# First weight slabs of each stage land in the idle attention-bias memory

**Trace summary.** The page is one execution under the profiler, slowest core; times in us unless marked ns, Lnnn a source line. Parts: engine busy times, 40 slices in busy tenths (PEclk is TensorE's granted clock), DMA queues, the critical chain, the costliest instruction groups (busy, mean ns, idle before and its releaser), DMA issues.

```text
span 2215.9 us, 31481 instructions
## 1 busy us (share of the span) xinstructions
PE 2163.5 (98%) x11274; PEld 1788.2 (81%) x11274; DVE 1188.5 (54%) x1927; ACT 916.2 (41%) x1506; POOL 169.0 (8%) x198
## 2 busy tenths in 40 slices
PE   7999999999999999999998999999999998999998
PEld 6778888887988888888875788888888778888887
DVE  4556555535365555544696456555446556555534
ACT  3545333434334433433545444333334544333332
POOL 2320000000000000000244300000001310000000
PEclk9999999999999999999999999999999999999999
DMA  7113333333323333333321033333333121333331
GB/s 258 51 60 100 97 100 96 102 97 105 125 85 96 95 95 96 101 107 102 116 82 33 1 105 104 97 99 97 103 114 106 49 95 58 95 95 95 113 96 57
DMA packets 58149, 209.35 MB, mean 94 GB/s; under 512 B 6688, under 2 KB 8912, under 8 KB 57680
## 3 DMA queue, kind: packets, MB, share of 16 engines
q1 hardware_dynamic: 54320, 189.84, 28.1%
q10 hardware_dynamic: 3744, 18.35, 2.3%
HBM read 206.05 MB, written 4.22 MB: 95 GB/s over the span
## 4 chain that ended last, share of the span: by engine, by line
PE 63%; ACT 3%; DVE 2%; issue 1%; DMA 1%; POOL 0%; POOLq 0%; DVEq 0%; ACTq 0%; SPq 0%
PE ps L1277 16%; PE ps L1225 12%; PE ps L1227 11%; PE ps L1226 11%; PE ps L1351 2%; PE ps L1239 1%; PE ps L1237 1%; PE ps L1238 1%; PE ps L1265 1%; ACT act L605 1%; DMA g_pre<-gains 1%; PE ps L1463 1%; PE ps L1475 1%; PE ps L1417 1%; PE ps L1488 0%
## 5 line engine op out<-in xcount | busy, mean ns | idle before, releaser
L1225 PE MATMUL ps<-h_hi,w_hi 128*128 128x512 f32 x1552 | 609.1, 392 | 0.0
L1227 PE MATMUL ps<-h_hi,w_lo 128*128 128x512 f32 x1552 | 604.6, 390 | 0.0
L1226 PE MATMUL ps<-h_lo,w_hi 128*128 128x512 f32 x1552 | 604.5, 389 | 0.0
L1177 DVE SCALAR_TENSOR_TENSOR work<-ps,conv_sb,work 128x511 f32<-128x511 f32 (+1 forms) x352 | 247.5, 745 | 437.3 <-ACT work L766 437.1
L1225 PEld LDWEIGHTS ps<-h_hi,w_hi 128*128 128x128 f32 x1552 | 291.7, 188 | 74.2 <-issue 11.5
L766 ACT ACTIVATE work<-ps,conv_sb 128x512 f32<-128x512 f32 x176 | 137.2, 779 | 516.5 <-PE ps L1227 487.3
L1227 PEld LDWEIGHTS ps<-h_hi,w_lo 128*128 128x128 f32 x1552 | 291.6, 188 | 61.4
L1226 PEld LDWEIGHTS ps<-h_lo,w_hi 128*128 128x128 f32 x1552 | 291.7, 188 | 59.2
L834 DVE TENSOR_TENSOR w_lo<-raw,w_hi 128x1024 fp32r<-128x1024 f32 x208 | 253.9, 1221 | 8.8
L486 ACT ACTIVATE w_hi<-raw 128x1024 fp32r<-128x1024 f32 x208 | 217.6, 1046 | 0.0
L831 DVE TENSOR_TENSOR w_lo<-raw,w_hi 128x1024 fp32r<-128x1024 f32 x96 | 120.0, 1256 | 133.2 <-ACT w_hi L484 131.9
(11 more groups left out here) (191 smaller groups left out, 2861.9 us busy)
## 6 DMA issues: line engine op xcount, KB each, us to landing
raw<-slabs SPq DMA_DIRECT2D x352, 512.0 KB, 3.6
bias<-bias_dram ACTq DMA_DIRECT2D x3, 2048.0 KB, 9.2
g_post<-gains ACTq DMA_DIRECT2D x8, 512.0 KB, 4.1
g_pre<-gains ACTq DMA_DIRECT2D x7, 512.0 KB, 5.1
x<-x_in SPq DMA_DIRECT2D x4, 512.0 KB, 6.3
bias_dram<-bias_rows SPq DMA_DIRECT2D x1, 2048.0 KB, 12.0
out<-x ACTq DMA_DIRECT2D x4, 512.0 KB, 2.6
g_pre<-gains SPq DMA_DIRECT2D x1, 512.0 KB, 6.5
```

Of the source, the lines that this page charges most:

```text
L1177: ve.scalar_tensor_tensor(y, ps[:, 2 * par + e, 0:SEQ - sh], conv_sb[:, L, t, tap:tap + 1], y, ALU.mult, ALU.add).then_inc(done, 1)
L1225: pe.matmul(ps[:, bank, :], hi, h_hi[:, k, :], start=k == 0, stop=False)
L1226: pe.matmul(ps[:, bank, :], hi, h_lo[:, k, :], start=False, stop=False)
L1227: last = pe.matmul(ps[:, bank, :], lo, h_hi[:, k, :], start=False, stop=k == KT - 1)
```

**Timings so far.**

| | before |
|---|---|
| time, median of 3 runs | 2215.73 us (2215.14 to 2216.36) |
| the profiled execution's own time | 2217.6 us |
| its span | 2215.9 us |
| TensorE busy | 2163.5 us (98%) |
| VectorE busy | 1188.5 us (54%) |
| ScalarE busy | 916.2 us (41%) |
| GpSimd busy | 169.0 us (8%) |
| granted TensorE clock, mean | 0.993 |
| slab loads | 352 of 512 KB, median 3.6 us from issue to landing |

**Computes.**

```python
for i in range(DEPTH):                      # 4 layers
    h = rms_norm(x, pre_mix)
    kind = i % 3
    if kind == 0:                           # layers 0 and 3
        m = swa_sink_attention(h, *mixers[i], rel_bias)
    elif kind == 1:                         # layer 1
        m = chunked_gmlp(h, *mixers[i])
    else:                                   # layer 2
        m = dsa_attention(h, *mixers[i], rel_bias)
    x = x + rms_norm(m, post_mix)
    x = x + rms_norm(conv_ffn(rms_norm(x, pre_ffn), *ffns[i]), post_ffn)
# conv_ffn: h = x @ w_up; causal depthwise conv of width 3; (silu(gate) * val) @ w_down
```

**Patch.** The early slabs no longer pass through `raw`. SyncE loads them into four places of the `bias` memory (`early_raw`), with semaphores of their own, as soon as the last use of the bias there is over; the ring's counts skip them (`made`). All four are split before the norms start, and the splitting of the fourth inside the norms goes away. In `down` the last four activation parts come before the last two ring splits, and the early splits stand in two pairs, each ahead of one of these. Behind attention the early splits stand ahead of the four last ring splits. The table load for the square root is last. The gain `g_pre` of the norm behind attention is loaded before or during the attention instead of behind it.

```diff
+        EARLY_TILES = {}
+        for L, (b, kind) in enumerate(zip(BASE, KINDS)):
+            out_end = b + IN_SLABS[kind] + OUT_SLABS
+            EARLY_TILES[out_end] = (0, 8) if kind == 2 else (8, 16)
+            if L + 1 < DEPTH:
+                EARLY_TILES[out_end + UP_SLABS + FFT] = (0, 16)
+        early_raw = bias.rearrange("p h s -> p (h s)").rearrange("p (j d) -> p j d", j=EARLY)
+        def passed(c):
+            return sum(n <= c for n in EARLY_TILES)
+        def made(c):
+            return c + 1 - EARLY * passed(c)
...
 # SyncE
-            with sp.Fori(1, SLABS // RAW) as i:
-                for r in range(RAW):
-                    sp.wait_ge(lo_made, RAW * i + (r - RAW + 1))
-                    sp.dma_start(raw[:, r, :], slabs[RAW * i + r]).then_inc(raw_in[r], 16)
+            def ring(c, i=0):
+                sp.wait_ge(lo_made, 4 * i + (made(c) - RAW))
+                sp.dma_start(raw[:, c % RAW, :], slabs[4 * i + c]).then_inc(raw_in[c % RAW], 16)
+            def early_slabs(n):
+                sets = passed(n) - 1
+                if sets:
+                    sp.wait_ge(early_lo, EARLY * sets)
+                for j in range(EARLY):
+                    sp.dma_start(early_raw[:, j, :], slabs[n + j]).then_inc(early_in[j], 16)
+            for L, kind in enumerate(KINDS):
+                n1 = BASE[L] + IN_SLABS[kind] + OUT_SLABS
+                n2 = n1 + UP_SLABS + FFT
+                if kind == 1:
+                    ring_slabs(BASE[L] + EARLY, n1 - RAW)
+                    early_slabs(n1)
+                    ring_slabs(n1 - RAW, n1)
+                else:
+                    ring_slabs(BASE[L] + EARLY, n1)
+                    if kind == 0:
+                        sp.wait_ge(sw_added, 2 * DOUBLES * (ATT[L] // 2 + 1))
+                    else:
+                        sp.wait_ge(at_added, 2 * DOUBLES)
+                    early_slabs(n1)
+                if L + 1 < DEPTH:
+                    ring_slabs(n1 + EARLY, n2 - RAW)
+                    early_slabs(n2)
+                    ring_slabs(n2 - RAW, n2)
+                else:
+                    ring_slabs(n1 + EARLY, n2)
...
 # ScalarE, norms
-                    order = (root_post, 0), (early_hi, n + EARLY - 1), (root_pre, 0), (root_post, 1), (hi, 0), (root_pre, 1), \
+                    order = (root_post, 0), (root_pre, 0), (root_post, 1), (hi, 0), (root_pre, 1), \
...
 # ScalarE, down
-                for c in range(4 * loops, tiles - 4):
+                for c in range(4 * loops, tiles - 6):
                     a_part(c + 2)
                     split_hi(n0 + c + AHEAD)
-                a_part(tiles - 2)
-                a_part(tiles - 1)
-                split_early(n0 + tiles, parts)
+                for c in range(tiles - 4, tiles):
+                    a_part(c)
+                n = n0 + tiles
+                for j in range(2):
+                    if n < SLABS:
+                        sc.wait_ge(a_made, parts - tiles + 8 if j == 0 else parts)
+                        split_early(n + 2 * j)
+                        split_early(n + 2 * j + 1)
+                    split_hi(n - 2 + j)
+                root_table()
...
 # ScalarE, attention; swa_mix has the same without the wait and the load
+                    if d == DOUBLES - 1:
+                        sc.dma_start(g_pre[:, :], gains[4 * L + 2].partition_broadcast(P)).then_inc(gains_in, 16)
...
+                sc.wait_ge(at_pT, 2 * DOUBLES)
+                for j in range(EARLY):
+                    split_early(nw + OUT_SLABS + j)
                 for c in range(4):
                     split_hi(nw + c + AHEAD)
-                split_early(nw + OUT_SLABS, 30 * L + OUT_SLABS)
+                root_table()
...
 # ScalarE, main program
-            load_gains(1, pre=False)
-            load_bias()
+            load_bias(0)
+            load_gains(1)
...
-                    load_gains(2 * L + 1, post=False)
...
-                    load_gains(2 * L + 3, pre=KINDS[L + 1] == 1)
+                    load_gains(2 * L + 3, pre=KINDS[L + 1] != 2)
```

More of the change, by code:

```diff
@@ L116, in build @@
         lo_made = sem("lo_made")
+        early_in = [sem(f"early_in{j}") for j in range(4)]
+        early_hi = sem("early_hi")
+        early_lo = sem("early_lo")
         w_used = sem("w_used")
@@ L220, in build @@
         EXTRA = 5
-        BOUNDARY = [0] + [n for b, k in zip(BASE, KINDS)
-                          for n in (b + IN_SLABS[k] + OUT_SLABS, b + IN_SLABS[k] + OUT_SLABS + UP_SLABS + FFT)]
         AFTER_POOL = {0: AHEAD}
@@ L230, in build, with early_made, weight_pair @@
         EARLY = 4
-        def early(c):
[L234 to L242, removed]
+        EARLY_TILES = {}
[4 more added lines that the diff above has]
+                EARLY_TILES[out_end + UP_SLABS + FFT] = (0, 16)
+        flat_act_r = act_r.rearrange("p a b -> p (a b)")
+        early_raw = bias.rearrange("p h s -> p (h s)").rearrange("p (j d) -> p j d", j=EARLY)
+        def passed(c):
+            return sum(n <= c for n in EARLY_TILES)
+        def early(c):
+            return any(0 <= c - n < EARLY for n in EARLY_TILES)
+        def made(c):
+            return c + 1 - EARLY * passed(c)
+        def early_made(c):
+            n = max(b for b in EARLY_TILES if b <= c)
+            return EARLY * (passed(n) - 1) + c - n + 1
+        def weight_pair(part, n):
+            if early(n):
+                b = max(b for b in EARLY_TILES if b <= n)
+                start = SEQ * EARLY_TILES[b][(n - b) // 2] + 2 * D * part
+                return flat_act_r[:, start:start + 2 * D].rearrange("p (s d) -> p s d", s=2)
+            return (w_hi, w_lo)[part][:, n % RING:n % RING + 2, :]
         def weight(part, c):
             if early(c):
-                return early_pair(part, c)[:, (c - BASE_OF(c)) % 2, :]
+                n = max(b for b in EARLY_TILES if b <= c)
+                return weight_pair(part, c - (c - n) % 2)[:, (c - n) % 2, :]
             return (w_hi, w_lo)[part][:, c % RING, :]
[L250 to L258, removed]
         def input_places(c, tiles):
@@ L375, in _, with ring_slabs @@
             sp.dma_start(bias_dram.rearrange("q h s -> h q s"), rows).then_inc(rows_out, 16)
-            with sp.Fori(1, SLABS // RAW) as i:
-                for r in range(RAW):
-                    sp.wait_ge(lo_made, RAW * i + (r - RAW + 1))
-                    sp.dma_start(raw[:, r, :], slabs[RAW * i + r]).then_inc(raw_in[r], 16)
+            def ring(c, i=0):
+                sp.wait_ge(lo_made, 4 * i + (made(c) - RAW))
+                sp.dma_start(raw[:, c % RAW, :], slabs[4 * i + c]).then_inc(raw_in[c % RAW], 16)
+            def ring_slabs(first, end):
+                loops = (end - first) // RAW
+                with sp.Fori(0, loops) as i:
+                    for r in range(RAW):
+                        ring(first + r, i)
+                for c in range(first + RAW * loops, end):
+                    ring(c)
+            def early_slabs(n):
[24 more added lines that the diff above has]
+                    ring_slabs(n1 + EARLY, n2)
             sp.wait_ge(out_done, 16 * TT)
@@ L441, in split_lo @@
                 if n > 0:
-                    pool.wait_ge(lo_made, n)
+                    pool.wait_ge(lo_made, made(n) - 1)
                 for c in range(n, end):
-                    pool.wait_ge(hi_made, c + 1)
-                    pool.tensor_tensor(weight(1, c), raw[:, c % RAW, :], weight(0, c).bitcast(f32),
+                    pool.wait_ge(hi_made, made(c))
+                    pool.tensor_tensor(w_lo[:, c % RING, :], raw[:, c % RAW, :], w_hi[:, c % RING, :].bitcast(f32),
                                        ALU.subtract).then_inc(lo_made, 1)
@@ L479, in split_hi, with split_early, root_table @@
                     return
[L480 to L499, removed]
+                sc.wait_ge(raw_in[c % RAW], 64 // RAW * i + 16 * (c // RAW + 1 - passed(c)))
+                if made(c) > RING:
+                    sc.wait_ge(w_used, 4 * i + (c - (RING + EARLY if early(c - RING) else RING) + 1))
+                sc.activation(w_hi[:, c % RING, :], raw[:, c % RAW, :], ACT.Copy).then_inc(hi_made, 1)
+            def split_early(c):
+                n = max(b for b in EARLY_TILES if b <= c)
+                sc.wait_ge(early_in[c - n], 16 * passed(n))
+                sc.activation(weight(0, c), early_raw[:, c - n, :], ACT.Copy).then_inc(early_hi, 1)
+            def root_table():
+                sc.activation(rt[:, 15:16], eps[:, 0:1], ACT.Sqrt)
             def load_gains(k, post=True, pre=True):
@@ L506, in load_gains, with load_bias @@
                     sc.dma_start(g_pre[:, :], gains[2 * k].partition_broadcast(P)).then_inc(gains_in, 16)
-            def load_bias():
-                sc.wait_ge(rows_out, 32)
+            def load_bias(L):
+                if L == 0:
+                    sc.wait_ge(rows_out, 32)
+                else:
+                    sc.wait_ge(early_lo, EARLY * passed(BASE[L]))
```

(46 more changed lines are left out.)

**Estimate beforehand.** The prediction took TensorE, busy for 98% of the span, as the bound; removing nearly all of 18.8 us of waits at seven joints gave 2215.7 - 18.8 = 2196.9 us, predicted as 2197 us, range 2191 to 2204 us.

**After the run.** New time over old: 0.987, so faster.

| | before | after |
|---|---|---|
| time, median | 2215.77 us (4 runs, 2215.14 to 2216.36) | 2187.10 us (4 runs, 2186.27 to 2187.78) |
| span of the profiled execution | 2215.9 us | 2184.5 us |
| TensorE busy | 2163.5 us | 2153.5 us |
| granted TensorE clock, mean | 0.993 | 0.998 |

The ratio of the times is 0.987, with a 95% interval of 0.9853 to 0.9888.

The account below looks back on a forecast made before the run.

Parts of the forecast that it names:

- all of the 18.8 us of recorded waits goes: At seven joints between projection and norms, transposes wait 18.8 us in 7 waits, longest 5.6 us; nearly all goes.
- the gain is 18.8 us and no more: Whole kernel: 2215.7 - 18.8 = 2196.9 us, with nothing added to TensorE's work.
- behind attention both the slabs' landing and the gain's load stand on the chain: Three joints behind attention: ScalarE waits 5.24 us for slabs, then the gain load takes 6.46 us before VectorE's norm.
- The 5.24 us: Behind attention: given as ScalarE's wait for the next stage's first slabs, which enter the raw ring after its last splits.
- the norm starts some 5 us earlier behind attention: Behind attention: VectorE's norm, at 1290.91 before, should start some 5 us earlier, removing the whole wait.
- the early splits fit into ScalarE's pause before the ring splits: Behind attention: four early splits fit into ScalarE's pause before the ring splits; no separate size given.
- behind down projections the early splits and the table load delay the first square, which will start about 2 us earlier: Four joints: splits (2.96 us) and table load (1.28 us) move; square about 2 us earlier, TensorE's wait 1 to 1.5.
- The strongest way to be slower: Early splits make last ring slabs late; TensorE waits 3 to 4 us at seven joints, about 2222 us; slower: 0.03.

**Why the prediction was right in kind and wrong in size.**

**The cause.** The kernel fell from 2215.8 to 2187.1 us because TensorE no longer waits at the seven joints between a projection and the norms behind it, and so also keeps its clock there. By the start times of like matmuls, the traces of before and after drift apart by 20.6 us across the three joints behind attention, and by 7.9 us across the four behind a down projection. Of the 20.6 us, 14.3 us are recorded waits (3.4 + 5.2 + 5.6, unrounded), 5.9 us are matmuls that had run at the half clock behind them, and the last 0.5 us is wait that the records hide: each wait cost 0.16 us more than its row says.

**Forecast: all of the 18.8 us of recorded waits goes.** Right. In the kernel after the transposes wait nowhere but at the kernel's start.

**Forecast: the gain is 18.8 us and no more.** This is the step that failed: the recorded waits were taken for the whole price of the joints. Two terms were missing from the sum.

The first is the clock. Before, TensorE's granted clock was 0.50, that is 1.2 GHz, behind the waits of 5.2 and 5.6 us, and 0.71 on average over the 3 us behind the wait of 3.4 us. From the first transposes to the second, with 24 matmuls between them, it took 8.01, 8.77 and 8.11 us; in the kernel after 6.34, 6.35 and 6.33 us at a granted clock of 1.00. The sum of the differences is 5.87 us. A kernel that left everything as before, but filled those waits with 58 matmuls by zero, took 2211.3 us against 2216.6 us of before beside it (ratio 0.998, interval 0.9971 to 0.9989), and its three stretches took 6.41, 6.35 and 6.33 us. So the loss comes from the idling, not from the loads or norms beside it. The low clock stood in the trace of before, in rows that the prediction doesn't use. The Trainium skill, "TensorE: Matmul & The Clock Gate", Part 1, says of the clock that "the default state is throttled, and activity releases the throttle". The filled waits agree with that.

The second is the size of the joints behind a down projection. Four waits of 1.1 us were read as the price, 4.5 us; the joints gave 2.0 us each and the last projection 0.65 us, 8.6 us in all, 4.1 us more. With the old order of the down projections put back alone, the kernel took 2195.9 us, 8.8 us more than with the new one. The forecast left out a second wait, for the last activation parts ahead of the final four tiles (recorded as 0.35 us, five times, 1.8 us), which the new order removes as well. And a wait read from matmul records is too short: records of successive matmuls overlap (24 of them take 5.47 us at 0.39 us each, so they start 0.23 us apart), and the last one before a wait covers 0.16 us of it. The drift shows just that: 0.51 us at a wait of 0.35 us, 1.29 us at one of 1.13 us. Over the nine waits it makes 1.4 us. The last 0.9 us of the 4.1 stands in the first matmuls behind each wait, which started further apart than their like in the kernel after. TensorE's weight loads (PEld) of the same two places idled longer than its matmuls:

```profile
681.03 0.30 PEld L1277 LDWEIGHTS ps<-w_hi,h_hi 128*128 128x128 f32 x2 [0.78 <-DVE h_lo L893]
...
693.34 0.85 PEld L1265 LDWEIGHTS ps<-ident,work 128*128 128x128 f32 x8 [1.55 <-DVE work L871]
```

That is 2.3 us together, where the matmuls show 1.5 us and the joint cost 2.0 us.

With these the sum is 18.8 + 5.9 + 0.5 + 4.1 = 29.3 us, against 29.2 us of drift in the traces and 28.7 us between the medians. The last 0.5 us is less than the runs of either kernel differ among themselves (before: 2213.2 to 2219.8 us in one set), so that it fits so well is partly luck.

**Forecast: behind attention both the slabs' landing and the gain's load stand on the chain.** Right, but they overlap, and a row was misread. The 5.24 us are the time of one slab's load from issue to landing; ScalarE's own pauses for slabs were 1.48, 0.95 and 0.77 us, 3.2 us together:

```profile
1280.36 1.06 ACT L499 ACTIVATE act_r<-raw 128x1024 fp32r<-128x1024 f32 x1 [1.48 <-DMA raw<-slabs]
1282.38 1.06 ACT L499 ACTIVATE act_r<-raw 128x1024 fp32r<-128x1024 f32 x1 [0.95 <-DMA raw<-slabs]
1284.22 1.06 ACT L499 ACTIVATE act_r<-raw 128x1024 fp32r<-128x1024 f32 x1 [0.77 <-DMA raw<-slabs]
```

The gain's early load alone, in the kernel before, brought 2207.9 us (ratio 0.9962, interval 0.9948 to 0.9976), 8.7 us less. The slabs and the new orders without it brought 2188.4 us, which is not clear of the 2187.1 us of the whole. Once ScalarE doesn't pause for slabs, it reaches the gain's load early enough for TensorE, wherever that stands. So the landing seems the larger cause; no run moved it without either the early gain or the new order.

**Forecast: the norm starts some 5 us earlier behind attention.** Right: its first step on VectorE started at 1290.91 us, now at 1271.66 us, where the matmuls ahead of the joint stand 13.3 us earlier, so 6.0 us were gained.

**Forecast: the early splits fit into ScalarE's pause before the ring splits.** They do, but that place is worth nothing: with the old order behind attention the kernel took 2187.0 us, against 2187.1 us. What counted there is that the slabs had landed: with only the gain moved the joints kept waits of 2.62, 2.35 and 1.68 us, and with the slabs in the bias memory, in the same order of splits, they have none.

**Forecast: behind down projections the early splits and the table load delay the first square, which will start about 2 us earlier.** Right. The square started at 685.99 us and now at 675.38 us, while the matmuls there stand 8.7 us earlier, so 1.9 us were gained. It now waits 2.80 us for TensorE, so the room there is larger than the delay was.

**The strongest way to be slower** was a last ring slab split too late. Nothing of it is seen: TensorE has no wait for a ring slab at any of the seven joints.

**What to carry to other kernels.**

A wait of TensorE costs more than its own length when the clock falls in it or just behind it: read the granted clock of the few microseconds behind each wait before pricing its removal, and add what the matmuls there take beyond the same matmuls elsewhere. Where early data passes through a ring that is still full, look for idle memory to land it in. Two causes on one chain don't add up, so measure each with the other absent. Price short waits by the drift between like instructions in two traces, not by the idle time between overlapping records. And before a sum is set against the medians, look how far apart the two traced executions themselves are.

**What the runs showed of the hardware.**

A wait's length alone did not settle whether the clock fell. In the kernel with only the gain's load moved, TensorE waited 2.62, 2.35 and 1.68 us at the three joints. Behind the longest of these the granted clock stayed at 1.00; behind the wait of 2.35 us it fell (stretch: its length, PE busy, granted clock, DMA share, GB/s; the first two rows are of the wait of 2.62 us):

```profile
173.33:176.33 3.00, 0.38 (x2) 1.00 0.32 59
176.33:179.33 3.00, 3.00 (x17) 1.00 0.29 116
...
1287.63:1290.63 3.00, 0.65 (x3) 1.00 0.30 70
1290.63:1293.63 3.00, 3.00 (x13) 0.60 0.26 105
1293.63:1296.63 3.00, 3.00 (x13) 0.83 0.00 0
```

The 24 matmuls behind it took until 8.00 us after the first transposes (1290.63 to 1298.63), against 6.41 us behind the wait of 2.62 us (176.33 to 182.74): 1.6 us lost to a wait of 2.35 us. What the longer wait had in its favour no run here tells.

The clock can also fall after the work has come back. Behind layer 0's attention in the kernel before, TensorE idled for 3.43 us at a granted clock of 1.00 and lost the clock only once it was busy again, for 1.7 us of lost time:

```profile
174.36:177.36 3.00, 0.00 (x0) 1.00 0.22 35
177.36:180.36 3.00, 3.00 (x14) 0.71 0.36 139
180.36:183.36 3.00, 3.00 (x12) 0.72 0.00 0
```

Matmuls by a stationary tile of zeros kept the clock at 1.00 as well as those of the real work did, in the three stretches measured.
